# Attention groups M and A with the transposed probabilities stationary, and one way of turning for the output projection

## The edit

In M and A the transposed probabilities become the stationary operand and the values the moving one, so a job's result lies tokens by features in 256 columns of one bank. VectorE multiplies it by the reciprocals of the four row sums as it copies it out; GpSimd's multiplication of the probabilities is gone. The result is stored to `o_tok_spill`, now 1,024 features wide, by one transfer per job instead of two. `w_o_block` reads all four groups from there and turns all of them: 24 units instead of 12, three ahead of the first product and the rest between the products of the first two chunks.

```diff
-    o_dram = nc.dram_tensor("o_spill", [KC * P, T], F32, kind="Internal").ap()
-    o_tok_dram = nc.dram_tensor("o_tok_spill", [T, 512], F32, kind="Internal").ap()
+    o_tok_dram = nc.dram_tensor("o_tok_spill", [T, D], F32, kind="Internal").ap()
...
-        one_head = tok is not None
+        one_head = len(jobs[0]["heads"]) == 1
...
-                    if one_head and not diff:
+                    if not diff:
...
-                    v_heads = jobs[j]["v_heads"]
-                    for two in range(2):
-
-                        its = [i for i, hp in enumerate(v_heads) if hp[0] // 2 == two]
-                        its.sort(key=lambda i: v_heads[i][0])
-                        mine = [[n for n, x in enumerate(sg) if x[0] == i] for i in its]
-                        for m in range(len(mine[0])):
-                            for i, blocks in zip(its, mine):
-                                _, kt, _, kn = sg[blocks[m]]
-                                hp = v_heads[i]
-                                part = 64 * (hp[0] % 2)
-                                last = pe.matmul(ps[part:part + 64, 6 + p % 2, two * P:two * P + r],
-                                                 v_of(kt)[0:kn, 64 * hp[1]:64 * hp[1] + 64], pt[0:kn, p % 2, blocks[m], 0:r],
-                                                 start=(m == 0), stop=(m == len(blocks) - 1))
+                    for n, (i, kt, _, kn) in enumerate(sg):
+                        vh = jobs[j]["v_heads"][i][1]
+                        first, final = n == 0 or sg[n - 1][0] != i, n == len(sg) - 1 or sg[n + 1][0] != i
+                        last = pe.matmul(ps[0:r, 6 + p % 2, 64 * i:64 * i + 64], pt[0:kn, p % 2, n, 0:r],
+                                         v_of(kt)[0:kn, 64 * vh:64 * vh + 64], start=first, stop=final)
...
-                    if nh > 1:
-                        if j >= 2:
-                            dve.wait_ge(S.p_ready, j - 1)
-                        dve.reciprocal(rden[0:r, j % 2, 0:nh], rsum[0:r, j % 4, 0:nh]).then_inc(S.den_ready, 1)
-                        return
                     if not diff:
                         if j >= 4:
                             dve.wait_ge(S.o_copied, j - 3)
-                        dve.reciprocal(rden[0:r, j % 4, 0:1], rsum[0:r, j % 4, 0:1]).then_inc(S.den_ready, 1)
+                        dve.reciprocal(rden[0:r, j % 4, 0:nh], rsum[0:r, j % 4, 0:nh]).then_inc(S.den_ready, 1)
...
-                    jb = jobs[pv_jobs[p]]
-                    r = jb["rows"]
+                    r = jobs[p]["rows"]
                     dve.wait_ge(S.pv_done, p + 1)
                     if p >= 4:
-                        dve.wait_ge(o_sem[p % 4], 16 * sum(n_out(x) for x in range(p % 4, p, 4)))
-                    dve.tensor_copy(osb[:, p % 4, :].rearrange("p (h c) -> p h c", c=P)[:, :, 0:r],
-                                    ps[:, 6 + p % 2, 0:2 * P].rearrange("p (h c) -> p h c", c=P)[:, :, 0:r]
-                                    ).then_inc(S.o_copied, 1)
+                        dve.wait_ge(o_sem[p % 4], 16 * (p // 4))
+                    to = osb[0:r, p % 4, :].rearrange("p (a b c) -> p a b c" if sinks else "p (b a c) -> p a b c", a=2, b=2)
+                    dve.tensor_tensor(to, ps[0:r, 6 + p % 2, 0:256].rearrange("p (a b c) -> p a b c", a=2, b=2),
+                                      rden[0:r, p % 4, :].rearrange("p (a b) -> p a b", a=2).unsqueeze(3).broadcast_to([r, 2, 2, 64]),
+                                      ALU.mult).then_inc(S.o_copied, 1)
...
-                for j in range(NJ):
-                    r, kn, nh = jobs[j]["rows"], jobs[j]["keys"], len(jobs[j]["heads"])
-                    if nh > 1:
-                        pool.wait_ge(S.den_ready, j + 1)
-                        v = prob[0:r, j % 4, :].rearrange("p (h c) -> p h c", c=256)[:, :, 0:kn]
-                        pool.tensor_tensor(v, v, rden[0:r, j % 2, 0:nh].unsqueeze(2).broadcast_to([r, nh, kn]),
-                                           ALU.mult).then_inc(S.p_ready, 1)
+                return
...
-                for p in range(NPV):
-                    jb = jobs[pv_jobs[p]]
-                    sp.wait_ge(S.o_copied, p + 1)
-                    for (row, nrow, col, ncol, src) in jb["out"]:
-                        sp.dma_start(o_dram[row:row + nrow, col:col + ncol], src(osb[:, p % 4, :])).then_inc(o_sem[p % 4], 16)
+                for n, t in enumerate(tiles):
+                    r = tile_rows(t)
+                    sp.wait_ge(S.o_copied, n + 1)
+                    sp.dma_start(o_tok_dram[t * P:t * P + r, tok:tok + 256], osb[0:r, n % 4, :]).then_inc(o_sem[n % 4], 16)
...
-        o_in = Region(R_Q, R_V).take("o_in", [P, 4, T])
-        w = Region(R_Q + 16 * T, R_V)
+        w = Region(R_Q, R_V)
+        o_am = w.take("o_am", [P, TILES, 512])
...
-        by_feature = [0, 1, 6, 7]
-        by_token = [4, 5, 2, 3]
-        units = [(k, part) for k in by_token for part in range(3)]
+        units = [(k, part) for k in order for part in range(3)]
+        source = {0: (o_am, 0), 1: (o_am, P), 6: (o_am, 2 * P), 7: (o_am, 3 * P), 2: (o_tok, 0), 3: (o_tok, P), 4: (o_tok, 2 * P), 5: (o_tok, 3 * P)}
+        loaded = {0: S.data_loaded0, 1: S.data_loaded1, 6: S.out1, 7: S.out1, 4: S.small_loaded, 5: S.small_loaded}
...
-                def load_feature(i):
-                    k = by_feature[i]
-                    sp.dma_start(o_in[:, i, :], o_dram[k * P:(k + 1) * P, :]).then_inc(f_sem[i], 16)
-
-                def load_tokens(c, sem):
-                    sp.dma_start(o_tok[:, 0:PT_TILES, c:c + 256],
-                                 o_tok_dram[0:SEQ, c:c + 256].rearrange("(t p) c -> p t c", p=P)).then_inc(sem, 16)
-                    sp.dma_start(o_tok[0:DEC, PT_TILES, c:c + 256], o_tok_dram[SEQ:T, c:c + 256]).then_inc(sem, 16)
-
-                load_feature(0)
+                def load_tokens(to, c, feat, n, sem):
+                    sp.dma_start(to[:, 0:PT_TILES, c:c + n],
+                                 o_tok_dram[0:SEQ, feat:feat + n].rearrange("(t p) c -> p t c", p=P)).then_inc(sem, 16)
+                    sp.dma_start(to[0:DEC, PT_TILES, c:c + n], o_tok_dram[SEQ:T, feat:feat + n]).then_inc(sem, 16)
+
+                load_tokens(o_am, 0, 0, P, S.data_loaded0)
                 load_w(0)
-                load_feature(1)
+                load_tokens(o_am, P, P, P, S.data_loaded1)
                 load_w(1)
-                load_feature(2)
-                load_tokens(0, S.out3)
-                load_feature(3)
-                load_tokens(256, S.small_loaded)
+                load_tokens(o_am, 2 * P, 768, 256, S.out1)
+                load_tokens(o_tok, 0, 256, 256, S.out3)
+                load_tokens(o_tok, 256, 512, 256, S.small_loaded)
                 sp.dma_start(x_t[:, :, :].rearrange("p k t -> p (k t)"), x_spill).then_inc(S.out0, 16)
...
-                high(0)
                 split_w(0)
-                high(1)
+                for u in range(3):
+                    unit_high(u)
                 split_w(1)
-                high(2)
+                for u in range(3, 9):
+                    unit_high(u)
                 act.wait_ge(S.out3, 32)
                 for rows, tiles in b_parts:
                     act.activation(b_sq[rows, tiles, :], o_tok[rows, tiles, 0:256], ACT.Square).then_inc(S.sq_done, 1)
-                high(3)
+                for u in range(9, 12):
...
-                low(0)
                 split_w(0)
-                low(1)
+                for u in range(3):
+                    unit_low(u)
                 split_w(1)
-                low(2)
+                for u in range(3, 9):
+                    unit_low(u)
                 for n, (rows, tiles) in enumerate(b_parts):
                     dve.wait_ge(S.sq_done, n + 1)
                     dve.tensor_reduce(b_ss[rows, tiles, :], b_sq[rows, tiles, :].rearrange("p t (h c) -> p t h c", c=HD),
                                       AX.X, ALU.add).then_inc(S.ss_done, 1)
-                low(3)
+                for u in range(9, 12):
...
                 def turn_unit(u):
                     k, part = units[u]
-                    if k < 4:
+                    if k in (2, 3):
                         pe.wait_ge(S.h_ready, part + 1)
                     else:
-                        pe.wait_ge(S.small_loaded, 32)
+                        pe.wait_ge(loaded[k], 32)
                     if u >= 2:
                         pe.wait_ge(S.tr_low, u - 1)
-                    c = (k - 2) * P
+                    o_from, c = source[k]
                     for t in (range(4 * part, 4 * part + 4) if part < 2 else [PT_TILES]):
                         r = tile_rows(t)
-                        last = pe.transpose(ps[:, 6 + u % 2, (t % 4) * P:(t % 4) * P + r], o_tok[0:r, t, c:c + P], ident[0:r, 0:r])
+                        last = pe.transpose(ps[:, 6 + u % 2, (t % 4) * P:(t % 4) * P + r], o_from[0:r, t, c:c + P], ident[0:r, 0:r])
```

(60 more changed lines are left out.)

## The computation

```python
def _attend(q, k, v, mask, scale, sink=None):
    s = einsum("nqhgd,nkhd->nhgqk", q, k) * scale
    if mask is not None: s = where(mask, s, NEG)
    ...                                   # group A: softmax with a sink logit added to the row
    p = softmax(s, axis=-1)
    return einsum("nhgqk,nkhd->nqhgd", p, v)

# in _layer:
oa = _window_prompt(aq, ak, av, ...)      # A: 4 heads of 64, window of 2-3 chunks of 64 keys, sinks
om = _attend(mq, mem_k, mem_v, None, ...) # M: 4 heads of 64, 256 memory tokens
# B: differential attention, subtracted and normalised per head;  C: latent attention
o = concatenate([oa, ob, oc, om], axis=-1)
x = x + o @ w["w_o"]
```

## Baseline

| what | value |
|---|---|
| median of three runs | 3257.39 us (3252.74 to 3262.34) |
| the profiled execution | 3255.39 us, its span 3253.6 us |
| mean granted clock of TensorE | 0.936 |
| TensorE busy | 2920.4 us, 90% |
| VectorE busy | 1807.6 us, 56% |
| ScalarE busy | 1197.6 us, 37% |
| GpSimd busy | 136.5 us, 4% |

### One profiled run, no edit

One profiled execution on the slowest core, in us unless ns is written; L12 is line 12 of the kernel. 1 busy time (PEld: TensorE's weight loads), 2 busy tenths in 40 slices (PEclk: granted clock), 3 DMA queues, 4 the chain that ended last, 5 costly groups with the idle time before them and its releaser, 6 DMA issues. The chain is left out here.

```text
span 3253.6 us, 49067 instructions
## 1 busy us (share of the span) xinstructions
PE 2920.4 (90%) x19080; PEld 2750.4 (85%) x19080; DVE 1807.6 (56%) x2899; ACT 1197.6 (37%) x2503; POOL 136.5 (4%) x228
## 2 busy tenths in 40 slices
PE   5888879789899999999968888788789999999997
PEld 3787768579899999999957868667789999999997
DVE  5466765643555555554665586465436555545554
ACT  5556644652322222222246474456413222212222
POOL 0200012000000000000002000120000000000000
PEclk7996989799999999999979979898899999999999
DMA  4110001022111111111031100110411111111111
GB/s 177 32 57 30 23 29 39 8 86 82 52 46 46 41 50 40 46 45 48 20 124 47 48 22 21 40 29 11 150 28 51 47 45 46 43 50 46 40 46 61
DMA packets 182436, 162.11 MB, mean 50 GB/s; under 512 B 14648, under 2 KB 170040, under 8 KB 181688
## 3 DMA queue, kind: packets, MB, share of 16 engines
q1 hardware_dynamic: 182200, 158.81, 15.5%
HBM read 129.92 MB, written 29.06 MB: 49 GB/s over the span
## 5 line engine op out<-in xcount | busy, mean ns | idle before, releaser
L1752 PE MATMUL ps<-h_hi,w_hi 128*128 128x352 f32 x2496 | 550.5, 329 | 49.6 <-DVE w_lo L1863 23.1
L1752 PE MATMUL ps<-h_hi,w_lo 128*128 128x352 f32 x2496 | 544.6, 325 | 6.9 <-issue 6.9
L1752 PE MATMUL ps<-h_lo,w_hi 128*128 128x352 f32 x2496 | 543.1, 326 | 0.0
L1752 PEld LDWEIGHTS ps<-h_hi,w_hi 128*128 128x128 f32 x2496 | 430.3, 192 | 64.7 <-issue 42.2
L1752 PEld LDWEIGHTS ps<-h_hi,w_lo 128*128 128x128 f32 x2496 | 433.3, 190 | 0.0
L1752 PEld LDWEIGHTS ps<-h_lo,w_hi 128*128 128x128 f32 x2496 | 429.7, 190 | 0.0
L2203 ACT ACTIVATE cv<-up,cols 128x1058 f32<-128x1058 f32 x88 | 112.0, 1273 | 737.9 <-issue 697.8
L774 PE MATMUL ps<-w_hi,h_hi 128*128 128x256 f32 (+1 forms) x1152 | 334.5, 290 | 24.1 <-DVE w_lo L944 18.2
L775 PE MATMUL ps<-w_lo,h_hi 128*128 128x256 f32 (+1 forms) x1152 | 328.8, 285 | 0.0
L776 PE MATMUL ps<-w_hi,h_lo 128*128 128x256 f32 (+1 forms) x1152 | 326.6, 284 | 0.0
L2314 DVE TENSOR_TENSOR x_t<-ps,x_t 128x1056 f32<-128x1056 f32 x176 | 221.0, 1256 | 159.5 <-PE ps L1752 158.8
(11 more groups left out here) (211 smaller groups left out, 4275.7 us busy)
## 6 DMA issues: line engine op xcount, KB each, us to landing
stage<-in_f_win SPq DMA_DIRECT2D x88, 512.0 KB, 3.8
stage<-in_f_wout SPq DMA_DIRECT2D x44, 512.0 KB, 3.7
stage<-in_w_in SPq DMA_DIRECT2D x40, 256.0 KB, 4.4
x_spill<-x_t SPq DMA_DIRECT2D x2, 4224.0 KB, 14.3
x_t<-x_spill SPq DMA_DIRECT2D x2, 4224.0 KB
stage<-in_w_o SPq DMA_DIRECT2D x16, 512.0 KB, 4.5
w_raw<-in_w_in SPq DMA_DIRECT2D x24, 256.0 KB, 3.9
o_in<-o_spill SPq DMA_DIRECT2D x8, 528.0 KB, 7.1
```

The costliest lines, as they stand in the source:

```text
L1752: last = pe.matmul(ps[:, s0 + b, 0:BAND], lh, rh_[:, b * BAND:(b + 1) * BAND], start=(first_k and n == 0), stop=(last_k and n == 2))
```

## Expected

TensorE was taken to bound the kernel in attention and output projection. Terms of -7, +14, +10 and +3 us gave +20 us, less 4 us for transposes in waits: 3257 + 16 = 3273 us, range 3254 to 3288 us.

## On the chip

| | median | runs |
|---|---|---|
| before | 3257.39 us | 19, 3249.49 to 3285.07 us |
| after | 3282.32 us | 19, 3264.31 to 3297.34 us |

A forecast was written before the change was run, and what follows sets the result against it.

The forecast's parts named there:

- Values, 14 us forecast as half exposed: Attention, groups M and A: 16 value instructions take about 2.0 instead of 1.09 us; 28 us of work, half exposed.
- GpSimd, 7 us forecast as gained: Attention: removing GpSimd's multiplication frees TensorE's eight waits of 13.2 us; half counted as gained, 7 us.
- Projection, 13 less 4 us forecast: Output projection, both layers: 10 us for more transposes, 3 us for a later first product, less 4 us for waits.
- 4 us taken off for transposes that fall into waits: Deduction from the +20 us sum, for transposes TensorE would run while it waits anyway.
- strongest way to the other side: Whole kernel: values hide behind ScalarE's order, early transposes raise the clock, 13 us of waits return; 3246 us; over 0.3% faster 0.13.

## Afterwards

### Why the prediction was right in sum, and where its steps missed

The forecast was 3273 us, 16 us more than before; the ratio gives 14 to 28 us more. The direction was right and so was the main reason. That the sum came so near is in part luck: a gain of 7 us did not come, the projection cost 4 us more than its 9 us, and 12 us came back in a block that the forecast left out; these misses cancel.

**The main cause** is the new form of the value products in groups M and A. The change's attention part alone, with the old output projection, is 1.0049 times the time before (1.0027 to 1.0072), about 16 of the 21 us, and the stages of group A alone account for 11 us. Sixteen value instructions took 1.09 us while two heads wrote the two halves of the array's columns side by side, and take 1.90 us with 128 stationary columns. With the old operands but the paired heads issued one after the other they took 1.58 us, and that alone made the kernel 1.0019 times as long (1.0005 to 1.0033). That order still let four products of one half of the columns overlap with four of the other; where it did not, one product started every 109 ns, against one every 112 ns in the new form and one pair every 109 ns in the old. So it is the lost pairing that costs, and hardly the 128 stationary columns. The Trainium skill, "TensorE: Matmul & The Clock Gate", Part 3 on packing small matmuls, says that products with few output columns run at once when they lie in different column groups. The trace agrees: products of a pair in the two halves of the columns started 5 to 8 ns apart.

**Values, 14 us forecast as half exposed.** The mechanism was right, its 0.9 us a job was 0.8 us. Of about 6 us more work in each stage of group A some 3 us show at an unchanged clock. Group A took 56.5 to 56.8 us in all eight stages of kernels with the old form, and 59.5 to 64.4 us, 61.9 us on average, in all six with the new one: about 11 us for the two layers. The stages of 59.5 and 59.6 us had 22.0 us at the lower clock (1.2 of 2.4 GHz), as before, so 3 us are the added work; those of 62.6 to 62.8 us had 28.9 to 32.6 us there, and the one of 64.4 us had 35.9 us. In M the same work hardly shows, 49.2 to 51.2 us in the old form and 50.8 to 51.1 us in the new one, as its time at the lower clock was 11.0 to 13.6 us in the old form and is 6.4 to 6.8 us in the new one. Counted at the full clock, which is an estimate, M went from 44.4 us (51.2 less half of 13.6) to 47.9 us (51.1 less half of 6.5). The first half of group B behind M took 99.2 us before and 102.4 us after, but 102 to 104 us in five of six stages of other kernels with the old form too. M and this half together took 151.7 us on average in the eight stages with the old form, with 13 to 23 us at the lower clock, and 152.4 us in the six with the new one, with 7 to 14 us. By this count the clock gave back in M most of what the values cost, and by these stages the attention lost some 12 us in the two layers.

**GpSimd, 7 us forecast as gained.** This step failed: "I count half as gained". Without the multiplication, with everything else as before, the kernel took 1.001 times as long (0.9982 to 1.0038) and group A stayed at 56.7 and 56.5 us. In A of layer 0 the weight loads of the transposes had waited 3.0 us for GpSimd and 1.2 us at issue; without it they waited 3.9 us at issue and 0.5 us for ScalarE, and the wait of the scores' weight loads for ScalarE stayed (9.3 and 9.1 us). With the multiplication put back into the kernel after, M took 51.0 us and A 62.8 and 62.6 us, within what they took without it (50.8 to 51.1 us and 59.5 to 64.4 us). The wait was real, but in TensorE's fixed order another one ended just behind it.

**Projection, 13 less 4 us forecast.** The stages lost 13.1 us: 4.9 us until the first product (3 forecast) and 8.2 us behind it (10 less 4 forecast). So of the 4 us taken off for transposes that fall into waits only 2 us were there. But the kernel with the new projection alone took 0.9993 times the time before (0.9968 to 1.0017), for the reason that follows.

**What the prediction did not have:** the feed-forward block, untouched in the source, became 5 to 7 us shorter in each layer, 11.9 us in all. At each of the three jumps back of its loop TensorE had two gaps of 0.7 to 1.3 us and now has one of 0.7 to 1.4 us: 13.0 us of gaps in the two layers became 6.3 us. The other 5 us are the clock: the block had 10.2 us at the lower clock, at half the full one, and now has none. Over all eight kernels the lower clock stood in five of the eight blocks with six gaps and in none of the eight with three, and each such stretch began within a microsecond of the end of a second gap. The kernel before with 36 small transposes ahead of the projection, in an idle wait, has the one gap too; its blocks take 705 us, without the lower clock, and the whole kernel 0.9955 times the time before (0.9931 to 0.998). So the turns of the projection did not shorten the block by what they compute, but by where they moved its instructions. TensorE's and the other engines' instructions come in by 167 packets of 2.74 MB together, 16.4 KB each; that the second gap is the wait for one of these is inferred, as no run moved a packet alone. The times of the packets fit: in all 24 second gaps a packet of 16,384 bytes started 0.2 to 1.0 us after the loop had begun again, and TensorE went on 1.2 to 1.5 us after it had ended. In the kernels with one gap such a packet starts there too, and nothing waits. The Trainium skill, "Runtime: NRT & Kernel Launch", Instruction fetch mechanics, states blocks of 16 KiB and a fetch before execution can go on when a jump's target isn't at hand; the gap at the jump back, 0.7 to 1.4 us, is in every trace here and agrees with it.

The account: 12 us (by the stages) to 16 us (by the ratio) in the attention, 13 us in the projection's stages, 12 us handed back in the feed-forward block, which leaves 4 to 8 us of the 21 to the clock in other stages and to scatter; the intervals of the two parts, 15 to 16 us wide, don't allow a finer account.

The forecast's strongest way to the other side, 3246 us, was not worked out in full: 13 us gained and 13 less 4 us for the projection give 3253 us, and the other 7 us stood for a clock brought up by the early transposes, which no row priced. The waits did not come back, and the projection with its wait was at the lower clock for 27.3 us instead of 30.7 us in layer 0 and for 34.1 us both times in layer 1.

**What stays open.** How far the clock's part in group A (59.5 to 64.4 us with the new form) is chance: four of its six stages with the new form had 7 to 14 us more time at the lower level than before, two had as much, none had less; and what brings the lower clock down in M with the new form. And the small transposes gained more than their block explains (15 us by the ratio, 11.8 us in the blocks); the projections were 1.0 and 3.6 us shorter as well, with 22.1 and 17.4 us at the lower clock instead of 23.2 and 25.2 us, while the first product came 1.0 us later in each layer. That was not taken apart.

### What to carry to other kernels

Products with 64 output columns that ran in pairs were cheaper here than the same products turned round to fill 128 columns (1.09 us against 1.90 us for sixteen), so the pairing has to be in the price before the operands are swapped. A wait that a row ascribes to an engine is worth its time only if nothing else in the fixed order ends just behind it: here 3.0 us of waits for GpSimd in one stage were worth nothing; look for the second-latest releaser. And where a long loop follows, compare a stage that the change doesn't touch before the difference is explained: 36 small transposes ahead of the loop moved it by 0.7 to 0.9%, and the kernel by 0.45%, against 0.64% for the change under study.

### What the runs showed that was not expected

- 36 transposes of 32 by 32 added ahead of the projection in each layer made the kernel 0.9955 times as long; the feed-forward block fell from 710.1 and 711.6 us to 704.9 and 705.0 us, with three gaps instead of six and no stretch at the lower clock instead of 3.4 and 6.8 us.
- With the old operands, products of two heads in the two halves of the columns started 5 to 8 ns apart, a pair every 109 ns; a product alone started every 109 ns, and every 112 ns with 128 stationary columns.
- The two layers repeat each other's lower-clock stretches: group M had 13.6 and 13.5 us of them in the two layers before and 6.5 us in both after, where TensorE was busy for 46.05 us instead of 43.05 us of the stage.
- Runs of the same kernel differ by more than the change: before spread from 3249.49 to 3285.07 us, and one profile had group C at the lower clock for 81.9 us, and so 20 to 29 us longer than in the other stages.
